# Gated-delta heads: the 128-wide level products of the triangular inverse become 64 by 64 tiles on both halves of TensorE's array

### What does this kernel compute?

```python
CHUNK = 64
...
def chunk_gated_delta(q, k, v, g, beta):
...
    lower = jnp.tril(jnp.ones((CHUNK, CHUNK), dtype=bool))
    strict = jnp.tril(jnp.ones((CHUNK, CHUNK), dtype=bool), -1)
    gdiff = g[..., :, None] - g[..., None, :]
    decay = jnp.where(lower, jnp.exp(jnp.where(lower, gdiff, 0.0)), 0.0)
    L = jnp.where(strict, jnp.einsum('bhncd,bhnmd->bhncm', kb, k) * decay, 0.0)
    eye = jnp.eye(CHUNK, dtype=f32)
    T = lax.linalg.triangular_solve(eye + L, jnp.broadcast_to(eye, L.shape),
                                    left_side=True, lower=True, unit_diagonal=True)
    u = jnp.einsum('bhncm,bhnme->bhnce', T, vb)
    w = jnp.einsum('bhncm,bhnmd->bhncd', T, kb * jnp.exp(g)[..., None])
    qk = jnp.where(lower, jnp.einsum('bhncd,bhnmd->bhncm', q, k) * decay, 0.0)
...
def first_block(...):
    for l in range(DEPTH):          # DEPTH = 2
        h = rmsnorm(x, norm_w[l])
        proj = h @ w_in[l]
...
        y_a = gated_delta_branch(q_a, k_a, v_a, ab_a, z_a, conv_w[l], a_log[l], dt_bias[l], gdn_norm_w[l])
...
        y_b = diff_attention_branch(q_b, k_b, v_b, z_b, cos, sin, diff_lambda[l], diff_subln_w[l], lambda_init)
```

### Which lines change?

The 16-to-32 and 32-to-64 levels no longer use 128 by 128 weights. Each of the four units is cut into its two 64-wide diagonal blocks, and each block is a matmul of its own with a 64-row, 64-column weight: block 0 on rows and columns 0 to 63 of the array, block 1 on rows and columns 64 to 127, writing to different banks. T and U are kept as 64-wide blocks, half as large. The 64-to-128 level computes only the one off-diagonal 64 by 64 corner of each unit (`corner_rows`, `corner`). The full U is assembled apart: GpSimd writes both diagonal blocks (and zeros elsewhere) in place of the third mask product (`diagonal`), and VectorE writes the negated corner (`corner_U`). The level copies of ScalarE and the subtractions of VectorE are split by array half. The number of TensorE instructions of the levels goes from 28 matmuls in a head to 44. The diff, without changes of constants and of buffer views that follow from it:

```diff
         c[:, C_MISC + 10 + l] = 1.0 - lam
+    c[:, C_MISC + 12:C_N] = np.arange(P)[:, None] // HALF == np.arange(2)[None, :]
 
     band = np.zeros((S, 4, S), np.float32)
...
@@ -172,18 +173,25 @@
 
         ds = bass.ds
 
-        def unit_half(ap, u, v, odd):
-
+        def part(h):
+
+            return slice(h * HALF, (h + 1) * HALF)
+
+        def unit_cols(ap, h, u, v, odd):
 
             c = 1 << v
-            e = odd ^ (u // 2)
-            return ap[:, u * P:(u + 1) * P].rearrange("p (b e c) -> p b e c", e=2, c=c)[:, :, e, :]
-
-        def half(ap, d, v, odd):
+            return ap[part(h), u, :].rearrange("p (b e c) -> p b e c", e=2, c=c)[:, :, odd ^ (u // 2), :]
+
+        def both_cols(ap, h, v, odd):
 
             c = 1 << v
-            e = odd ^ d
-            return ap[:, 2 * d * P:2 * (d + 1) * P].rearrange("p (b e c) -> p b e c", e=2, c=c)[:, :, e, :]
+            one = ap[part(h), 0, odd * c:(odd + 1) * c]
+            step = 2 * HALF - c if odd else 2 * HALF + c
+            return bass.AP(one.tensor, one.offset, [list(one.ap[0]), [step, 2], [2 * c, 2 * HALF // (2 * c)], [1, c]])
+
+        def unit_ps(ap, h, v, at):
+
+            return ap[part(h), at:at + 4 * 32].rearrange("p (d k c) -> p d k c", d=2, c=1 << v)
 
 
...
         bias_at = [17, 18, 19, 20, 21, 10, 11, 12]
-        Us_f = [wk(n) for n in range(2)]
-        Us = [units(f) for f in Us_f]
-        T_f, V_f = wk(2), wk(3)
-        T, V = units(T_f), units(V_f)
-        Lv = [units(wk(4 + q)) for q in range(TOP)]
+        U = units(wk(0))
+        U64_f = [wk(1 + 0.5 * n, 0.5) for n in range(2)]
+        U64 = [f.rearrange("p (u c) -> p u c", c=HALF) for f in U64_f]
+        T64_f, V64_f = wk(2, 0.5), wk(3, 0.5)
+        T64, V64 = (f.rearrange("p (u c) -> p u c", c=HALF) for f in (T64_f, V64_f))
+        V32 = V64_f[:, 0:P].rearrange("p (u c) -> p u c", c=32)
+        Lv = [units(wk(4 + q)) for q in range(TOP - 1)]
+        TV_AT, VU_AT = 256, 384
         vbeta, kk2, us, wSt, qsoh = (units(wk(n)) for n in (7, 8, 9, 14, 15))
         kbg, kend = kk2[:, 0:2, :], kk2[:, 2:4, :]
         wT, St = wSt[:, 0:2, :], wSt[:, 2:4, :]
...
@@ -671,31 +683,68 @@
                     if parts[-1] == KC - 1:
                         mm.then_inc(s("z_ps"), 1)
 
-                def inverse_rows(n, q):
-
-                    pe.wait_ge(s("gd_lvl"), (hb + n) * TOP + q + 1)
+                def block_rows(n, q):
+
+                    pe.wait_ge(s("gd_lvl"), TOP * hb + (q + 1 if n == 0 else TOP * n + q))
                     if q == 0:
                         pe.wait_ge(s("gd_t0"), hb + n + 1)
                     else:
-                        pe.wait_ge(s("gd_t"), (hb + n) * 2 + q)
+                        pe.wait_ge(s("gd_t"), (hb + n) * 2 + 1)
                     for u in range(4):
-                        mm = pe.matmul(pb[V_BANK[q]][:, u * P:(u + 1) * P], Lv[q][:, u, :], T[:, u, :], start=True, stop=True)
+                        for h in range(2):
+                            if q == 0:
+                                mm = pe.matmul(pb[h][part(h), u * 32:(u + 1) * 32], Lv[0][part(h), u, part(h)],
+                                               unit_cols(T64, h, u, LOW, 0), start=True, stop=True)
+                            else:
+                                mm = pe.matmul(pb[h][part(h), u * HALF:(u + 1) * HALF], Lv[1][part(h), u, part(h)],
+                                               T64[part(h), u, :], start=True, stop=True)
                     mm.then_inc(s("gd_v_ps"), 1)
 
-                def inverse_halves(n, q):
-
-                    v, U, U_f = LOW + q, Us[n % 2], Us_f[n % 2]
-                    pe.wait_ge(s("gd_vcopy"), (hb + n) * TOP + q + 1)
-                    if q > 0:
-                        pe.wait_ge(s("gd_u"), (hb + n) * TOP + q)
-                    if q < 2:
-                        for u in range(4):
-                            mm = pe.matmul(unit_half(pb[1], u, v, 0), U[:, u, :], unit_half(V_f, u, v, 0), start=True, stop=True)
-                        mm.then_inc(s("gd_tv_ps"), 1)
-                    if q > 0:
-                        for u in range(4):
-                            mm = pe.matmul(unit_half(pb[0], u, v, 1), V[:, u, :], unit_half(U_f, u, v, 1), start=True, stop=True)
-                        mm.then_inc(s("gd_vu_ps"), 1)
+                def block_turns(n):
+
+                    pe.wait_ge(s("gd_vcopy"), (hb + n) * TOP + 1)
+                    for u in range(4):
+                        for h in range(2):
+                            mm = pe.matmul(pb[h][part(h), TV_AT + u * 32:TV_AT + (u + 1) * 32], U64[n % 2][part(h), u, :],
+                                           V32[part(h), u, :], start=True, stop=True)
+                    mm.then_inc(s("gd_tv_ps"), 1)
+
+                def block_halves(n):
+
+                    U_n = U64[n % 2]
+                    pe.wait_ge(s("gd_vcopy"), (hb + n) * TOP + 2)
+                    pe.wait_ge(s("gd_u"), (hb + n) * TOP + 1)
+                    for u in range(4):
+                        for h in range(2):
+                            pe.matmul(pb[h][part(h), VU_AT + u * 32:VU_AT + (u + 1) * 32], V64[part(h), u, :],
+                                      unit_cols(U_n, h, u, LOW + 1, 1), start=True, stop=True)
+                    for t in range(NT):
+                        for d in range(2):
+                            u = 2 * d + t
+                            mm = pe.matmul(pb[d][part(d), TV_AT + u * 32:TV_AT + (u + 1) * 32], U_n[part(d), u, :],
+                                           unit_cols(V64, d, u, LOW + 1, 0), start=True, stop=True)
+                    mm.then_inc(s("gd_tv_ps"), 1)
+
+                def corner_rows(n):
+
+                    pe.wait_ge(s("gd_t"), (hb + n) * 2 + 2)
+                    pe.wait_ge(s("gd_u"), (hb + n) * TOP + 2)
+                    for t in range(NT):
+                        for d in range(2):
+                            u = 2 * d + t
+                            mm = pe.matmul(pb[d][part(1 - d), t * HALF:(t + 1) * HALF], LT_all[part(d), n, u, part(1 - d)],
+                                           T64[part(d), u, :], start=True, stop=True)
+                    mm.then_inc(s("gd_v_ps"), 1)
+
+                def corner(n):
+
+                    pe.wait_ge(s("gd_vcopy"), (hb + n) * TOP + 3)
+                    for t in range(NT):
+                        for d in range(2):
+                            u = 2 * d + t
+                            mm = pe.matmul(pb[1 - d][part(d), VU_AT + t * HALF:VU_AT + (t + 1) * HALF], V64[part(1 - d), t, :],
+                                           U64[n % 2][part(1 - d), u, :], start=True, stop=True)
+                    mm.then_inc(s("gd_vu_ps"), 1)
 
                 def attention_qk(n):
                     if n > 0:
...
@@ -778,25 +826,25 @@
                 pe.wait_ge(s("seg_sb"), (l + 1) * 12)
                 for n in range(H):
 
-                    inverse_rows(n, 0)
+                    block_rows(n, 0)
                     if n > 0:
                         chunk_state(n - 1)
                     attention_qk(n)
                     z_part(n, [0])
-                    inverse_halves(n, 0)
+                    block_turns(n)
                     if n > 0:
                         chunk_ws(n - 1)
                     z_part(n, [1])
-                    inverse_rows(n, 1)
+                    block_rows(n, 1)
                     scores(n)
                     if n > 0:
                         chunk_out(n - 1)
-                    inverse_halves(n, 1)
+                    block_halves(n)
                     kv_rows(n)
                     z_part(n, [2, 3])
-                    inverse_rows(n, 2)
+                    corner_rows(n)
                     z_part(n, [4, 5])
-                    inverse_halves(n, 2)
+                    corner(n)
                     attention_pT(n)
                     z_part(n, [6, 7])
                     chunk_uw(n)
...
@@ -1286,7 +1334,11 @@
 
                 def level_copy(n, q):
                     act.wait_ge(s("gd_v_ps"), (hb + n) * TOP + q + 1)
-                    act.activation(V, units(pb[V_BANK[q]][:, :]), ACT.Copy).then_inc(s("gd_vcopy"), 1)
+                    for h in range(2):
+                        rows_of = part(h if q < 2 else 1 - h)
+                        cols = 2 * P if q == 1 else P
+                        last = act.activation(V64_f[rows_of, 0:cols], pb[h][rows_of, 0:cols], ACT.Copy)
+                    last.then_inc(s("gd_vcopy"), 1)
 
                 def uw_copies(n):
...
@@ -1782,10 +1834,11 @@
 
                 def base_inverse(n):
 
-                    U4 = Us[n % 2].rearrange("p (d t) (b c) -> p d t b c", d=2, c=BASE)
+                    U4 = U64[n % 2].rearrange("p (d t) (b c) -> p d t b c", d=2, c=BASE)
+                    NBLK = HALF // BASE
                     for d in range(2):
```

(77 more changed lines are left out.)

### Where does the old version spend its time?

The page is one execution under the profiler, slowest core; times in us unless marked ns, Lnnn a source line. Parts: engine busy times, 40 slices in busy tenths (PEclk is TensorE's granted clock), DMA queues, the critical chain, the costliest instruction groups (busy, mean ns, idle before and its releaser), DMA issues.

```text
span 2144.2 us, 23346 instructions
## 1 busy us (share of the span) xinstructions
PE 2046.5 (95%) x9042; PEld 1045.9 (49%) x9042; DVE 739.5 (34%) x2021; ACT 446.0 (21%) x1073; POOL 106.6 (5%) x84
## 2 busy tenths in 40 slices
PE   7999999999999999999996999999999999999998
PEld 6754777444874677644454333333333333333334
DVE  4559566211568666411143111111111111111112
ACT  2151445210133254311121000000000000000003
POOL 0021121000013122000000000000000000000000
PEclk9999999999999999999997999999999999999999
DMA  6643211343453221245724899999999999999993
GB/s 213 237 155 119 79 40 40 121 154 117 157 213 119 102 71 49 79 151 211 264 92 171 362 427 428 427 429 428 429 428 429 429 427 429 428 429 429 428 427 116
DMA packets 103066, 551.27 MB, mean 257 GB/s; under 512 B 9005, under 2 KB 13521, under 8 KB 77906
## 3 DMA queue, kind: packets, MB, share of 16 engines
q1 hardware_dynamic: 101138, 549.73, 63.7%
q10 hardware_dynamic: 1856, 0.56, 0.1%
HBM read 547.07 MB, written 3.21 MB: 257 GB/s over the span
## 4 chain that ended last, share of the span: by engine, by line
PE 76%; DMA 18%; DVE 4%; ACT 1%; issue 1%; SPq 0%; DVEq 0%; ACTq 0%
PE bank L558 26%; PE bank L1063 13%; DMA ring<-w_gate_up_dram 8%; DMA region<-w_gate_up_dram 8%; PE bank L1089 7%; PE bank L808 5%; PE bank L670 3%; PE bank L861 3%; PE bank L1021 2%; PE bank L1007 2%; PE bank L682 2%; PE bank L945 1%; PE bank L693 1%; PE bank L1055 1%; DMA region<-p_dram 1%; DVE region L1874 1%
## 5 line engine op out<-in xcount | busy, mean ns | idle before, releaser
L1063 PE MATMUL bank<-ring,region 128*64 128x512 f32 x1280 | 288.2, 599 | 16.2 <-DMA ring<-w_gate_up_dram 16.2
L2136 DVE TENSOR_SCALAR region<-bank 128x512 f32<-128x512 f32 x32 | 22.1, 692 | 730.1 <-PE bank L1063 730.1
L558 PE MATMUL bank<-ring,hT 128*128 128x512 f32 (+1 forms) x464 | 194.8, 577 | 0.0
L1063 PEld LDWEIGHTS bank<-ring,region 128*64 128x64 f32 x1280 | 88.0, 137 | 214.5 <-issue 176.5
L1063 PE MATMUL bank<-region 128*64 128x512 f32 x768 | 172.2, 595 | 13.6 <-DMA region<-w_gate_up_dram 13.6
L558 PE MATMUL bank<-ring,region 128*128 128x512 f32 x400 | 175.3, 598 | 4.5 <-ACT region L1155 4.5
L558 PE MATMUL bank<-hT,ring 128*128 128x256 f32 x768 | 174.3, 389 | 3.4 <-DMA ring<-w_in_dram 3.4
L558 PEld LDWEIGHTS bank<-hT,ring 128*128 128x128 f32 x768 | 149.5, 196 | 27.3 <-issue 6.0
L1089 PE MATMUL bank<-ring,region 128*64 128x512 f32 x640 | 142.6, 595 | 10.4 <-DVE region L2146 6.9
L558 PEld LDWEIGHTS bank<-ring,hT 128*128 128x128 f32 x464 | 87.5, 190 | 99.9 <-issue 98.5
L1502 ACT ACTIVATE region<-region 128x512 f32<-128x512 f32 x32 | 20.2, 630 | 523.2 <-DVE region L2136 523.2
(11 more groups left out here) (343 smaller groups left out, 2354.8 us busy)
## 6 DMA issues: line engine op xcount, KB each, us to landing
ring<-w_gate_up_dram SPq DMA_DIRECT2D x80, 2048.0 KB, 31.0
region<-w_gate_up_dram SPq DMA_DIRECT2D x48, 2048.0 KB, 32.3
ring<-w_in_dram SPq DMA_DIRECT2D x44, 2048.0 KB, 7.8
ring<-w_down_dram SPq DMA_DIRECT2D x40, 2048.0 KB, 35.3
region<-w_down_dram SPq DMA_DIRECT2D x24, 2048.0 KB, 35.3
ring<-w_out_dram SPq DMA_DIRECT2D x5, 2048.0 KB, 7.9
ring<-rows_scratch SPq DMA_DIRECT2D x4, 2048.0 KB, 9.2
ring<-w_pa_dram SPq DMA_DIRECT2D x4, 2048.0 KB, 7.6
```

The lines of the kernel that those rows point to most:

```text
L558: mm = pe.matmul(dst, lhs(k), w(k), start=(k == 0), stop=(k == n_k - 1))
L1063: mm = pe.matmul(pb[g][hf * 64:(hf + 1) * 64, :], XT[:, 2 * (j % 2) + kk, j // 2, :], wj[:, kk, c:c + NB], start=False, stop=(j == 3 and k ...
L2136: dve.tensor_scalar(gm, pb[0][:, :], 7.0, None, ALU.min).then_inc(s("g_clamped"), 1)
```

### How fast was the old version?

| what | value |
|---|---|
| time, median of 3 runs | 2145.86 us (2145.57 to 2147.35) |
| profiled execution: its own time | 2146.05 us |
| profiled execution: span | 2144.2 us |
| mean granted clock | 0.987 |
| PE busy | 2046.5 us (95%) |
| DVE busy | 739.5 us (34%) |
| ACT busy | 446.0 us (21%) |
| POOL busy | 106.6 us (5%) |
| 128x256 matmuls of line 558 | 768 instructions, 174.3 us busy |

### What did the forecast say?

TensorE, busy 19.92 of 20.00 us, was taken to bound the head loop. Gains of 0.8 us ahead of the k and v rows and 0.1 behind made 0.9 a head, 14 us in 16 heads: 2132 us, range 2108 to 2152.

### Did it help?

The edit saved 1.3% of the run time.

| | before | after |
|---|---|---|
| time, median of 4 runs each | 2145.72 us (2144.22 to 2147.35) | 2118.33 us (2115.96 to 2119.59) |
| ratio after to before | | 0.9873, 95% interval 0.9857 to 0.9889 |
| span of the profiled execution | 2144.2 us | 2115.7 us |
| its mean granted clock | 0.987 | 0.986 |

The kernel is 27 us faster, 1.27%. The predicted 2132 us lay on the right side and its range (2108 to 2152 us) held the time, but the gain was twice the 14 us of the sum.

The account below looks back on a forecast made before the run.

Parts of the forecast that it names:

- the sum: Head loop: 0.8 us gained ahead of the k and v rows plus 0.1 behind, 0.9 a head, 14 us in 16 heads.
- TensorE sets the pace of the head loop: Head loop: TensorE is busy 19.92 of 20.00 us, so what the level products take less shortens the loop.
- the stretch behind the k and v rows: VectorE's chain runs unbroken there, so the corner products' saving of some 0.8 us mostly becomes waiting; 0.1 us gained a head.
- The pace of the small instructions: Level products ahead of the k and v rows: 0.04 us each, so 72 cost 2.9 us instead of 4.4.
- The edges between tile shapes: TensorE in each head: changing between tile shapes takes back roughly 0.1 us at each of some seven edges.
- the stretch ahead of the k and v rows: TensorE's level products there: 2.9 us instead of 4.4, less the cost of the edges, leaves 0.8 us gained a head.
- The way to the other side: Small tiles not side by side, 0.06 us each: 72 cost 4.3 us, edges 0.7, 2156 us; chance of slower 0.20.

### Why was the prediction right in direction and range, and half as large as the gain?

**That TensorE sets the pace of the head loop** was right. It was busy 19.92 of 20.00 us there before, and what its batches lost shortened the loop: a head went from 20.36 to 18.61 us, and the two head loops together lost 27.6 us of the 28.5 us between the two profiled spans. The exception is the stretch behind the k and v rows, where VectorE's chain ends last before and after. ScalarE's copies became more instructions, but they fitted in.

**The main cause is that 64 by 64 products on the two halves of the array run side by side.** Four batches of each head went from 4.44 to 2.60 us although they have 72 instructions instead of 40. With each product of three such batches issued twice, evenly, a batch of 32 took 1.07 us; with the same 32 spread three to one over the halves it took 1.51 us, and the kernel was 22 us slower (2165.09 against 2143.07 us). The count and the sizes are equal in both, so a price for each instruction alone cannot explain it, and work side by side does. Within one half an instruction costs 0.0575 us, about half of the 0.11 us of a 128-column one. At that price without company the 72 instructions would have taken 4.1 us, and with the 0.5 us of the edges (below) nothing would have been gained. The 64 by 32 and the 64 by 64 products take nearly the same (0.59 and 0.61 us a batch), so the columns that stream do not set the pace; that the 64 columns of their weights do fits all batches here, but no run changed the weights' columns alone. The Trainium skill, page "TensorE: Matmul & The Clock Gate", section "LDWEIGHTS (loading the stationary operand)", says that the time of a weight load in ns is its number of columns divided by 1.2, whatever its rows. By that figure 64 columns would take 53 ns (an estimate), and the 0.0575 us lie 8% above it.

**The pace of the small instructions was the term that was mis-sized first.** The prediction bounded it by 0.03 to 0.055 us, half of a 128-column load with or without company, and took 0.04 us. Measured with the edge that ends each batch it was 0.036 us (2.60 / 72), and 0.03 us for each one added: the low end, since both halves are filled evenly.

**The edges between tile shapes were sized about right.** The prediction charged seven of them with 0.1 us, 0.7 in a head, from one batch of half-height products, whose time it had also used for the pace of an instruction; that the size came out was in part luck. The work around the small batches took 10.58 us instead of 10.06, 0.52 us more, beside what is inside the 2.60 us. With two batches cut in two by 128-wide products, two more edges cost 0.21 us at the one and 0.22 us at the other, 0.1 us each. The Trainium skill, page "TensorEngine Tiling (Array Packing)", section "Key Properties", says that changing the tiling mode drains the engine; the trace agrees with a cost at that place, 0.1 us. Together the stretch ahead of the k and v rows gained 1.32 us where 0.8 had been predicted: 8 of the 14 us that the sum was short.

**The step that failed is the one on the stretch behind the k and v rows.** The prediction said that VectorE's chain there was unbroken at 4.80 us, so that the two smaller corner products would mostly turn into waiting, 0.1 us gained, and that VectorE's subtractions would fit in their old gaps. The bound was real: TensorE now waits 0.38 us for that chain, more than the 0.22 us of before. But the chain was taken to stay as long as it was. It became 1.05 us shorter. It holds two scalings of softmax rows that took 1.66 us before, where their pair takes 0.61 us when GpSimd leaves it alone: GpSimd's third mask product, released by the third row product, ran right beside them. After the change GpSimd's third operation is released by a VectorE step and runs earlier, beside VectorE work that reads PSUM and isn't slowed (0.68 us before and after). And the chain was taken to begin when it did, but it begins 0.61 us later against the k and v rows: VectorE's two subtractions now both wait for one signal behind all the small products, where one used to run while TensorE was still at the other product (0.48 us), and the second, split by array half, takes 0.62 us instead of 0.40. Together the stretch gained 0.43 us (5.86 to 5.43), 5.3 us more than predicted in 16 heads. The rows that the sum rested on showed the chain's start and end and not what lay within; the mean of the scalings, 874 ns beside 481 ns for the two-input merge of the same rows, was there to be read.

**How much hangs on it:** with GpSimd's new product held back until the softmax work, nothing else changed, the kernel took 2130.37 us, 13 us more, and TensorE's wait grew from 0.38 to 1.23 us. That is close to the predicted 2132 us, but by luck: a head gained 1.32 us ahead of the k and v rows, where 0.8 had been predicted, and lost 0.41 behind them, where 0.1 should have been gained. With the third mask product moved away in the kernel before, nothing else changed, only 3 us were gained (2141.28 us), as TensorE had 128-wide products to run meanwhile. So the gains don't add: 13 of the 27 us hang on GpSimd's being out of VectorE's way, though moving it by itself brings 3. The Trainium skill, "GPSIMD Engine Reference", section "1. Specifications", says that GpSimd shares its SBUF interfaces with VectorE, with contention when VectorE runs an instruction in a two-port mode or with two SBUF inputs. The trace agrees for two SBUF inputs, a pair of which took 1.85 us instead of 0.76; the scalings, 1.66 us instead of 0.61, have one such input, and no trace names the mode they ran in.

**The way to the other side** was that small tiles would not run side by side and cost 0.06 us each. In one half they do cost that, 0.0575 us. What made the difference is that the code takes turns between the halves: with the same products issued half by half a batch took 0.84 us instead of 0.59 and the kernel 2132.93 us.

Left open: whether products on all four 64 by 64 quarters would run side by side (only the two diagonal quarters, or pairs across, were used here), and why a batch issued half by half takes 0.84 us, about midway between the 0.59 us of taking turns and the 1.05 us estimated for no work side by side (0.59 and eight times 0.0575).

### What carries over to other kernels?

Small float32 products pay on TensorE when they go to disjoint halves of the array, the two halves get the same number of them and the code takes turns between the halves; count 0.0575 us for an instruction in the fuller half with 64-column weights, and 0.1 us for each change of tile shape, so keep small batches in one piece. Before saying that a chain on another engine caps the gain, look within it for an instruction that takes longer than its size explains, and for what GpSimd does beside it: moving that is part of the change whether it was meant or not. Ask also which semaphore now releases GpSimd's work, since a stall that costs 3 us in one order of work cost 13 us in a tighter one. And where two products come to share one signal, look at what used to start on the first: here that put VectorE's chain 0.61 us back in each head.

### What did the runs show of the hardware that I had not expected?

- A scaling on VectorE with nothing but SBUF operands, even one of two elements in a row, stood still beside a GpSimd product until that ended: 1.08 us instead of 0.23 beside a product of 1.04 us. Products of two SBUF inputs were held up as well (1.85 us instead of 0.76 for a pair). VectorE's instruction with an input in PSUM kept its 0.68 us beside one.
- The order of issue within a batch of 16 is worth a factor: 0.59 us when the array halves take turns, 0.84 us half by half.
